# A decoder layer's expert stage: one interleaved pass over two tables, or two passes with the retrieval beside the first

### What is the reference?

```python
def one(xb):                                   # peer(); heads 8, K = 16, 128 sub-keys a side
    qh = (xb @ w_q).reshape(tb, PEER_HEADS, 2, PEER_DKEY // 2)
    s = jnp.einsum('thsd,hskd->thsk', qh, sub_keys)
    sv, si = lax.top_k(s, K)
    cand = (sv[:, :, 0, :, None] + sv[:, :, 1, None, :]).reshape(tb, PEER_HEADS, K * K)
    cv, ci = lax.top_k(cand, K)
    i1 = jnp.take_along_axis(si[:, :, 0], ci // K, axis=-1)
    i2 = jnp.take_along_axis(si[:, :, 1], ci % K, axis=-1)
    eid = i1 * PEER_NKEYS + i2
    gate = jax.nn.softmax(cv, axis=-1)
    a = jnp.einsum('td,thkd->thk', xb, u_tab[eid])
    coef = gate * jax.nn.gelu(a, approximate=False)
    return jnp.einsum('thk,thkd->td', coef, v_tab[eid])

x = x + g1 * m                                 # layer()
hf = rmsnorm(x, norm2_w) * (1 + sc2) + sh2
x = x + g2 * peer(hf, peer_w_q, peer_sub_keys, peer_u, peer_v)
return rmsnorm(x, final_norm_w)                # trunk()
```

### Which lines change?

The expert stage becomes two passes. The first goes over the 128 input-table tiles: the high part of the weights multiplies the high and low parts of the activations side by side (512 columns), the low part the high activations (256); ScalarE and VectorE add the halves, ScalarE applies GELU, and the activations go to DRAM. The retrieval is cut into pieces, and VectorE does one piece at each tile; gate groups are of 8 tokens over all 128 expert rows, and the gates go to DRAM too. The second pass goes over the output table in row order with the coefficients as stationary operand and 512 table columns moving, 24 matmuls a tile; the sum of all 128 tiles stays in the eight PSUM banks. The 8 sample tokens leave both passes: their 128 rows of each table are gathered by indirect DMA. The result has tokens on partitions, so the end of the kernel (second residual, norm) is rewritten. Semaphores are reused by another name with an offset (`past`).

```diff
-GT = 11
-NG = T // GT
-QE = 32
+GT = 8
+NG = TP // GT
+TG = 32
+NE = 128
+def group_slot(g):
+    return 31 + 2 * g if g < NG // 2 else 65 + 2 * (g - NG // 2)
+GROUP_AT = {group_slot(g): g for g in range(NG)}
 # TensorE
+            def u_tile(u):
+                n, b = L_E + u, u % 2
+                pe.wait_ge(sem("hi_ready"), n + 1)
+                if u < 2:
+                    pe.wait_ge(sem("q_ready"), N_Q + SLOTS)
+                else:
+                    pe.wait_ge(sem("z_ready"), u - 1)
+                both = ps[:, b, :].rearrange("p (a t) -> p a t", a=2)
+                for k in range(KT):
+                    mm(both, whi[:, b, k, :], hU[:, k, :, 0:TP], k == 0, False)
+                pe.wait_ge(sem("lo_ready"), n + 1)
+                for k in range(KT):
+                    last = mm(ps[:, b, 0:TP], wlo[:, b, k, :], hU[:, k, 0, 0:TP], False, k == KT - 1)
+                last.then_inc(gemm_done, 1)
+            def gate_group(g):
+                b = g % 2
...
                 for j in range(GT):
                     for part in range(3):
-                        last = mm(ps[:, bank + b, j * QE:(j + 1) * QE], Aoh[:, b, j, :], Boh[:, b, j, part, :],
-                                  part == 0, part == 2)
+                        last = mm(ps[:, 2 + 2 * b + j // 4, (j % 4) * P:(j % 4 + 1) * P], Aoh[:, b, j, :],
+                                  Boh[:, b, j, part, :], part == 0, part == 2)
+            for u in range(NE):
+                u_tile(u)
...
+                g = GROUP_AT.get(u - 2)
+                if g is not None:
+                    gate_group(g)
...
+            def v_block(tb, parts, e, c, first, last):
+                for coef, w, begins, ends in parts:
+                    for q in range(4):
+                        one = mm(ps[:, 4 * tb + q, :], coef[:, c, e, tb * P:(tb + 1) * P],
+                                 w[:, e % 2, 4 * q:4 * q + 4, :].rearrange("p k n -> p (k n)"),
+                                 first and begins, last and ends)
+                return one
 # ScalarE
+            for u in range(NE):
+                high_u(u)
+                if u >= 1:
+                    half(u - 1)
+                if u >= 2:
+                    gelu(u - 2)
...
+                g = GROUP_AT.get(u - 3)
+                if g is not None:
+                    gate_copy(g)
 # VectorE
+            def one_hots(g):
+                b, t0 = g % 2, g * GT
+                if g >= 2:
+                    dve.wait_ge(sem("g_ps"), g - 1)
+                tt(Soh[:, b], over(iota, GT), over(i2T[:, t0:t0 + GT], P, 2), ALU.is_equal).then_inc(sem("soh_ready"), 1)
+                tt(Aoh[:, b], over(iota, GT), over(i1T[:, t0:t0 + GT], P, 2), ALU.is_equal).then_inc(sem("aoh_ready"), 1)
+            def add_halves(u):
+                dve.wait_ge(sem("half_ready"), u + 1 + past("half_ready"))
...
+                tt(z[:, u % 3, :], zh[:, u % 2, :], ps[:, u % 2, 0:TP], ALU.add).then_inc(sem("z_ready"), 1)
+            found = retrieval()
+            for u in range(NE):
+                next(found, None)
+                low(L_E + u + 1, (u + 1) % SLOTS)
+                if u >= 1:
+                    add_halves(u - 1)
 # GpSimd
-                tt(Boh[:, b], over(Soh[:, b], 3, 2), over(gp[:, bass.ds(t0, GT), :], QE, 3), ALU.mult
-                   ).then_inc(sem("boh_ready"), 1)
+                tt(Boh[:, b], over(Soh[:, b], 3, 2), over(gp[:, t0:t0 + GT, :], P, 3), ALU.mult).then_inc(sem("boh_ready"), 1)
+            def gather(dst, table, b):
+                return pool.indirect_dma_start(out=dst, out_offset=None, in_=table,
+                                               in_offset=bass.IndirectOffsetOnAxis(ap=eid[:, b:b + 1], axis=0))
```

More of the change, by code:

```diff
@@ L266, in build @@
         gvb = view(cv_off + TV * T, 16, 128)
[L269 to L277, removed]
-        small_off = left[0]
[L279 to L293, removed]
+        left[0] = tmp_off
+        hU, hU_f = take_r(KT, 2, T)
+        Aoh_off = left[0]
+        Aoh = take_b(2, GT, 128)
+        Boh_off = left[0]
+        Boh = take_b(2, GT, 3, 128)
+        z = take(3, TP)
+        xs1 = take(KT, TS)
+        eid = take(TS).bitcast(U32)
+        a_s = take(TS)
+        assert left[0] <= SB, left[0]
+        left[0] = Aoh_off
+        cand_s, work_s = take(1, 256), take(256)
+        cvv_s = take(1, 16)
+        ciu_s, rcu_s = take(1, 16).bitcast(U32), take(1, 16).bitcast(U32)
+        rcf_s, gsum_s = take(1, 16), take(2)[:, 0:1]
+        tk_s = take(3, 16)
+        oh_s = take(24, 16)
+        assert left[0] <= Boh_off
+        hs = view(Boh_off, D, parts=TS)
+        x1t = view(hT_off, 2, D)
+        stage = view(xT_off, 128, TG)
+        left[0] = cv_off
+        sk_off = left[0]
+        sk = take(16, 128)
+        work_off = left[0]
+        work = take(2048)
+        cand_off = left[0]
+        cand = take(8, 256)
+        oh_off = left[0]
+        oh = take(128, 16)
+        Qs_off = left[0]
+        Qs = take(16, 128)
+        small_off = left[0]
         sv, sif = take(16, 16), take(16, 16)
@@ L300, in build @@
         tkI1, tkI2, tkG = take(128), take(128), take(128)
-        gT = take(T)
+        i1T, i2T, gT = take(T), take(T), take(T)
+        gp = take_b(T, 3)
         sv_s, siu_s = take(6, 16), take(1, 16).bitcast(U32)
-        assert left[0] <= small_off + 2 * SLOTS * T
+        zh = take(2, TP)
+        assert left[0] <= br_off, left[0]
         left[0] = sqb_off
         sv_2, siu_2 = take(16, 16), take(16, 16).bitcast(U32)
+        qst_off = left[0]
         qst = take(SLOTS, TP)
         assert left[0] <= xT_off
-        qT = acc
+        Soh = view(qst_off, 2, GT, 128, of=BF16)
+        qTs = view(oh_off, 16, TS)
+        ug = (view(sk_off, D), view(work_off, D))
+        hb = (view(Qs_off, D), view(oh_off, D))
+        vg = (ug[0], ug[1], hb[0], hb[1])
+        left[0] = cand_off
+        Cs = take(TS, 32)
+        rows_s = take(512)
+        xs2, sqs, rsum, rn = take(KT, TS), take(KT, TS), take(TS), take(TS)
+        assert left[0] <= oh_off
+        diag = view(Qs_off, KT, 128)
+        g2b, fnwb = view(xT_off, D), view(xT_off + D, D)
+        left[0] = sk_off
+        A = take(2, 4, TP)
+        Gv = take(2, 8, 4, TG)
+        cl, _ = take_r(2, 4, TP)
+        ch, ch_f = take_r(2, 4, TP)
+        craw = view(small_off, 4, TP)
+        x2 = view(tmp_off, 2, D)
+        junk = view(tmp_off + 2 * D, 2, 4, 512)
+        ss, rstd = view(tmp_off + 4 * D, 2, 4), view(tmp_off + 4 * D + 8, 2)
         block = ctx.enter_context(nc.Block())
@@ L374, in _, with expert @@
[L374 to L378, removed]
+            v_rows = a["peer_v"].rearrange("(a b) d -> b a d", b=P)
+            def expert(n, src, at):
+                sp.wait_ge(lo_ready, n - SLOTS + 1)
+                sp.dma_start(wring[:, at % SLOTS, :, :].rearrange("p k n -> p (k n)"), src).then_inc(landed[at % SLOTS], 16)
@@ new lines, in operands @@
+            def operands(i, b):
+                sp.dma_start(A[:, b].rearrange("p e t -> p (e t)"), a["a_dram"][i]).then_inc(sem(f"ld_act{b}"), 16)
+                sp.dma_start(Gv[:, b].rearrange("p g e t -> p g (e t)"), a["g_dram"][i]).then_inc(sem(f"ld_gate{b}"), 16)
+            for u in range(SLOTS):
+                expert(L_E + u, a["peer_u"][u], u)
+            for u in range(NE + 3):
+                n = u + SLOTS
+                if n < NE:
+                    expert(L_E + n, a["peer_u"][n], n)
+                elif n < NE + SLOTS:
+                    expert(L_E + n, v_rows[n - NE], n)
+                if u >= 3:
+                    e = u - 3
+                    sp.wait_ge(sem("gelu_done"), e + 1 + past("gelu_done"))
+                    sp.dma_start(a["a_dram"][e // 4, :, e % 4 * TP:(e % 4 + 1) * TP], z[:, e % 3, :]).then_inc(sem(f"act_stored{e % 3}"), 16)
+                if u == S_ROWS + 5:
+                    sp.wait_ge(sem("hs_ready"), 4)
+                    sp.dma_start(a["hs_dram"], hs[0:TS]).then_inc(sem("hs_stored"), 16)
+                g = GROUP_AT.get(u - 4)
+                if g is not None and g % 4 == 3:
+                    sp.wait_ge(sem("g_copied"), 2 * g + 2)
+                    sp.dma_start(a["g_dram"][:, :, g // 4, :].rearrange("i p (e t) -> p i e t", t=TG), stage.rearrange("p (i e) t -> p i e t", e=4)
+                                 ).then_inc(sem("g_stored"), 16)
+                if u == S_NORM + 4:
+                    sp.wait_ge(sem("ys_ready"), 1 + past("ys_ready"))
+                    sp.dma_start(o["ys"], xs2).then_inc(sem("ys_stored"), 16)
+                if u == NE - 6:
+                    sp.wait_ge(sem("g_stored"), 16 * (TP // TG) + past("g_stored"))
+                    sp.wait_ge(sem("comb_done"), TS + past("comb_done"))
+                    for r, most in enumerate((48, 48, 32)):
+                        sp.wait_ge(sem(f"act_stored{r}"), most + past(f"act_stored{r}"))
+                    for i in range(2):
+                        operands(i, i)
```

(278 more changed lines are left out.)

506 lines of the change are left out of this document (258 added, 248 removed).

### What did one profiled run look like?

The page is one execution under the profiler, slowest core; times in us unless marked ns, Lnnn a source line. Parts: engine busy times, 40 slices in busy tenths (PEclk is TensorE's granted clock), DMA queues, the critical chain, the costliest instruction groups (busy, mean ns, idle before and its releaser), DMA issues.

```text
span 2890.3 us, 55547 instructions
## 1 busy us (share of the span) xinstructions
PE 2478.7 (86%) x21845; PEld 2339.2 (81%) x21845; DVE 1940.0 (67%) x2565; ACT 1022.2 (35%) x1156; POOL 473.0 (16%) x220
## 2 busy tenths in 40 slices
PE   6499995788669681269999999999999999999998
PEld 2199995555459681159999999999999999999998
DVE  0467665443186678987877878777787877766666
ACT  1166693111033330133333333333333333333333
POOL 0000001465120000551211212121121211000000
PEclk9699998899679895569999999999999999999999
DMA  9455543588557440015444444444544444445453
GB/s 381 195 182 182 176 172 123 214 322 312 177 204 250 158 145 0 0 59 176 161 161 162 174 162 162 176 161 161 176 159 163 162 174 161 176 175 185 177 176 131
DMA packets 71439, 500.31 MB, mean 173 GB/s; under 512 B 8132, under 2 KB 8396, under 8 KB 14320
## 3 DMA queue, kind: packets, MB, share of 16 engines
q1 hardware_dynamic: 64368, 465.38, 44.4%
q0 software_dynamic: 6912, 32.50, 3.4%
HBM read 483.51 MB, written 14.35 MB: 172 GB/s over the span
## 4 chain that ended last, share of the span: by engine, by line
PE 81%; DVE 10%; DMA 4%; issue 3%; ACT 1%; POOL 1%; DVEq 0%; SPq 0%; ACTq 0%; POOLq 0%
PE ps L391 78%; DVE sb L1102 6%; DMA sb<-in_w_ada 3%; PE ps L429 2%; DVE sb L1108 1%; DVE sb L1105 1%; DMA sb<-rows_dram 0%; DVE sb L1551 0%; DVE sb L1501 0%; DVE sb L1498 0%; POOL sb L1692 0%; DVE sb L1499 0%; ACT sb L854 0%; DVE sb L1497 0%; DVE sb L1500 0%
## 5 line engine op out<-in xcount | busy, mean ns | idle before, releaser
L391 PEld LDWEIGHTS ps<-sb,sb 128*128 128x128 f32 (+1 forms) x20888 | 2298.3, 178 | 370.9 <-issue 245.7
L391 PE MATMUL ps<-sb,sb 128*128 128x264 f32 (+4 forms) x20888 | 2340.9, 273 | 286.2 <-DVE sb L1102 82.0
L1102 DVE TENSOR_TENSOR sb<-sb,sb 128x2048 fp32r<-128x2048 f32 (+12 forms) x1065 | 1360.1, 1312 | 466.0 <-ACT sb L854 320.4
L854 ACT CAST sb<-sb 128x2048 fp32r<-128x2048 f32 x340 | 650.9, 1915 | 536.1 <-PE ps L391 536.1
L1692 POOL TENSOR_TENSOR sb<-sb,sb 128x1056 bf16<-128x1056 bf16 (+3 forms) x157 | 427.7, 2731 | 1281.2 <-DVE sb L1102 1212.7
L1102 DVE TENSOR_TENSOR sb<-sb,ps 128x264 f32<-128x264 f32 (+2 forms) x577 | 253.3, 451 | 125.6 <-PE ps L391 101.2
L1066 ACT ACTIVATE sb<-ps 128x264 f32<-128x264 f32 x128 | 50.1, 391 | 463.9 <-PE ps L391 463.9
L429 PE MATMUL ps<-sb,sb 128*32 128x512 f32 x768 | 118.7, 716 | 33.6 <-DMA sb<-in_w_ada 22.7
L1037 ACT COPY sb<-ps 128x352 f32 x96 | 82.3, 857 | 127.8 <-PE ps L391 127.8
L1102 DVE TENSOR_TENSOR sb<-ps,sb 128x256 f32<-128x256 f32 (+6 forms) x45 | 13.5, 327 | 155.6 <-PE ps L391 149.7
L1108 DVE SCALAR_TENSOR_TENSOR sb<-sb,sb,sb 128x288 f32<-128x288 f32 (+3 forms) x220 | 95.1, 461 | 22.2 <-DMA sb<-v_dram 4.1
(11 more groups left out here) (127 smaller groups left out, 479.5 us busy)
## 6 DMA issues: line engine op xcount, KB each, us to landing
sb<-in_peer_u SPq DMA_DIRECT2D x128, 1024.0 KB, 4.8
sb<-in_peer_v SPq DMA_DIRECT2D x128, 1024.0 KB, 4.9
sb<-in_w_ada SPq DMA_DIRECT2D x96, 1024.0 KB, 7.7
sb<-in_w_in SPq DMA_DIRECT2D x52, 1024.0 KB, 4.8
sb<-in_w_out SPq DMA_DIRECT2D x16, 1024.0 KB, 5.0
sb<-in_w_q SPq DMA_DIRECT2D x16, 1024.0 KB, 4.8
sb<-rows_dram POOLq DMA_DIRECT2D x1, 4096.0 KB, 12.3
sb<-in_state_ssd POOLq DMA_DIRECT2D x8, 512.0 KB, 5.9
```

What stands on the lines that cost most here:

```text
L391: return pe.matmul(out, l, r, start=start, stop=stop)
L854: act.copy(whi[:, slot % 2], wring[:, slot]).then_inc(sem("hi_ready"), 1)
L1102: return dve.tensor_tensor(out, x, y, op)
```

### What were the times without the change?

| | |
|---|---|
| time, median of 3 runs | 2890.86 us (2887.14 to 2895.79) |
| span of the profiled execution | 2890.3 us |
| PE busy | 2478.7 us (86%) |
| DVE busy | 1940.0 us (67%) |
| ACT busy | 1022.2 us (35%) |
| POOL busy | 473.0 us (16%) |
| DMA moved | 500.31 MB, mean 173 GB/s |
| chain that ended last | PE 81%, DVE 10%, DMA 4%, issue 3% |

### What was predicted before the run?

The expert stage before was taken as bound by TensorE. Start 1073, plain tiles 349, pairs 538, sample and transposition matmuls 25, output pass 678 and tail 15 gave 2678 us; predicted 2680, 8 times in 10 between 2565 and 2780.

### What happened to the run time?

The edit saved 7.5% of the run time.

The kernel after the change takes 2672.89 us (median of 4 runs, 2669.56 to 2682.77) against 2889.0 us before (median of 4 runs, one of them new): a ratio of 0.9251, 95% interval 0.9231 to 0.9270.

The account below looks back on a forecast made before the run.

Parts of the forecast that it names:

- The first step of the forecast: Ahead of the expert stage: retrieval goes beside the input pass, so the 195 us gap with TensorE nearly idle should go.
- The sum: Whole kernel: 1073 + 349 + 538 + 25 + 678 + 15 = 2678 us.
- input pass with its gate groups and sample work: Input pass: 64 plain tiles (349 us), 32 pairs (538), sample and transposition matmuls (25).
- The stall at the gate groups: Gated input tiles: VectorE's split comes behind GpSimd's product; a pair takes 16.8 us; without the stall about 2540 us.
- The step that failed: Gate groups: GpSimd's operation grows from 3.17 us for 1056 elements to 8 to 9 us for 3072.
- its own sum for VectorE: Gated pair: one-hot 1.15, GpSimd 8.9, two splits 4.6, two additions 0.9, retrieval 1.3, in all 16.8 us.
- The matmuls: Both passes: 220 ns for 512 columns, 119 for 256; input tile 5.45 us, output tile 5.3.
- The line: Matmul times: drawn through 122 ns for 264 columns and 30 ns for a gate matmul's 32.
- The way to slower: Gated pairs: VectorE, GpSimd and TensorE run in turn, 24 us each, about 2910 us; slower has chance 0.03.

### Why the time came out as forecast, though two terms did not

**The main cause.** The change took 2889.0 us to 2672.9 us mainly because the expert retrieval, which had kept TensorE nearly idle for 195 us in front of the expert stage, now runs on VectorE, ScalarE and GpSimd beside the input tiles. The traces put 195 of the 222 us between the two spans there. With the retrieval up to the 16th gate group put back in front of the input pass (with its stores), and the matmuls and PSUM sums of the change kept, the kernel took 2810.7 us, 138 us more: 204 us of retrieval stood ahead, and the input pass got 70 us shorter. So about 138 of the gain of 216 us is the hiding of this part, what it costs the input pass included; cheaper tiles, about 71 us (below), are the second cause. The first step of the forecast, that this gap goes, was right in kind and in size.

**The sum.** The forecast put 2678 us together from terms, and the trace has 2668. Two of its terms were mis-sized, by -53 and +39 us, so that their errors nearly cancelled; that the total came within 10 us is luck:

| term | forecast, us | trace, us |
|---|---|---|
| start of the input pass | 1073 | 1072 |
| input pass with its gate groups and sample work | 912 | 859 |
| output pass | 678 | 717 |
| tail | 15 | 20 |

**The stall at the gate groups: mechanism right, size too large.** The forecast said that VectorE's weight split would wait while GpSimd multiplies the gate into a one-hot, that two tiles with one group would take 16.8 us, and that this would cost 138 us. The split did wait: over the tiles with gate groups its mean is 3.76 us instead of 2.29, and single splits took 6.4 us. But two tiles with one group took 14.5 us (463 us for 32 such pairs). With GpSimd's product cut to a third (two of the gate's three parts left out) the pairs took 12.9 us and the kernel 2624.5 us. The stall is thus worth about 50 us. The step that failed is the length of GpSimd's operation. From 3.17 us for 1056 elements the forecast went to 8 to 9 us (in proportion it is 9.2) for 3072; measured were 2.81 us for 1024 and 6.22 us for 3072, that is 1.67 ns an element and 1.1 us that does not grow. With 6.2 us in place of the forecast's 8.9, its own sum for VectorE gives about 14 us a pair, near the 14.5 measured. VectorE's second one-hot takes 1.2 us and is just running when GpSimd begins. That the constant part is a wait for it was not tried, but three lengths fit it: less what was left of that one-hot (1.05 us for 1024 and 3072 elements, 1.35 us for 1056 in the kernel before, where the one-hot took 1.61), the product takes 1.72, 1.68 and 1.72 ns an element.

**The matmuls: estimate too low.** The forecast drew a line through 122 ns for 264 columns and 30 ns for a bf16 matmul of 32 columns, and had 220 ns for 512. Measured were 233 ns, so an output tile is 5.60 us and not 5.3, and the output pass 39 us longer. The line mixed two kinds of matmul: with the output pass cut into 256 columns at a time each took 120 ns, which gives 0.44 ns a column and 6.6 ns for each matmul, where the forecast had 0.40 and 17. A plain input tile was 5.56 us instead of 5.45 (the forecast's own 220 and 119 ns give 5.42).

**Where the rest of the cheaper tiles went.** From 5.86 to 5.56 and 5.60 us, 256 tiles save about 71 us, and the gate matmuls 23 (71.3 to 48.4 us busy). By the 0.44 ns a column an estimated 43 of the 71 us are the 384 columns fewer a tile, since the sample tokens left the passes (12,288 for 12,672); cutting the output pass into 256 columns cost 20 us. The expert stage got only 25 us shorter. The sample tokens' own matmuls and the transpositions give back 30 us (sum of their groups in the input pass; the forecast had 25), and TensorE's idle time 25 (from 23 to 48 us). Some 14 us are not accounted for one by one; the lower clock in the gated tiles is of that size (their matmuls were busy for 17 us less with the shorter product, at a clock of 1.00 for 0.97), but that it is this was not shown.

**The way to slower,** with VectorE, GpSimd and TensorE taking turns at 24 us a pair, did not come: at 14.5 us a pair TensorE was busy for 423 of the 463 us of the tiles with gate groups.

### What carries over to other kernels?

When a serial stretch of small operations on one engine leaves the main engine idle, cutting it into pieces that fit the spare time of each tile can win most of the stretch: here 138 us for a part that takes 204 us by itself. Look for the tiles where the pieces do not fit; beside the main engine's own share of the hidden work, those are what it costs. An operation's length on another size is better read from two sizes than scaled through zero: the constant part made a 6.2 us operation look like 8 or 9. And when a forecast comes out right, its terms should still be checked against the trace one by one, as here a stall sized nearly three times too large made up for a matmul sized too small.

### What did the runs show of the hardware?

GpSimd's two-input product holds up some of VectorE's operations until it ends, and not others: the split of two SBUF operands took 6.4 us instead of 2.29, a tensor-scalar operation of 128 elements 3.02 instead of 0.23, while a reduction of 2048 elements took its usual 2.28 us under a running product. The Trainium skill says this on the page "SBUF — State Buffer", section "Who interferes with whom": a VectorE instruction with two SBUF inputs contends with a GpSimd instruction that reads SBUF, copies, casts and tensor-scalar operations can, and a reduction never does. The traces agree in all three cases seen here.

What such waits cost is more than the idle time. In the gated tiles the granted clock was 0.97 on average: eight times, for 27 of the 463 us together, it was at the lower level of 1.2 GHz, each time at the end of a wait of TensorE of 1.95 to 3.62 us or within 1.5 us behind it; other waits of 2 us were not followed by it. With the shorter product it was 1.00 over the same tiles. In the retrieval put back in front, TensorE was busy for 67 of 204 us at a mean clock of 0.56, and a gate group's 24 matmuls of 128 columns took 2.72 us, against 1.51 us beside the tiles (48.4 us for 32):

```profile
L527 PE MATMUL ps<-sb,sb 128*128 128x128 bf16 x384 | 43.5, 310 | 93.3 <-issue 71.2 <-POOL sb L2122 22.1
L519 PE MATMUL ps<-sb,sb 128*128 128x128 bf16 x768 | 48.4, 219 | 0.0
```

Work moved under a busy engine can thus be done at the higher clock too. It is not so for every matmul: those of 32 columns in the kernel before took 31.6 ns in the gap (25.0 us for 792, at a clock of 0.50) and 30.0 ns beside the tiles (57.5 us for 1914).
